# A decoder block on 8 cores: twelve of the modulation's weight blocks taken as dot products on VectorE

## What was changed

The blocks 8 to 19 of the modulation leave TensorE. Their weights are stored transposed on the host, so that a partition holds the 1,024 weights of one output; `c` is loaded once as a bf16 row in every partition (`CROW`), and VectorE takes each output column as one `scalar_tensor_tensor` of 1,024 elements with an accumulated sum, two per block. They stand at the end of VectorE's chunks 1 to 7: one block in chunk 1, two in each of 2 to 6, one in 7. The bias is added once for all twelve blocks. The ring's order of loads moves with them, and the ring's slots of these blocks come free by VectorE.

```diff
@@ -44,7 +44,8 @@
 
 EARLY = [(0, 0), (0, 1), (1, 0), (1, 1), (2, 0), (2, 1), (3, 0)]
 FIRST = (7, 0, 1, 2, 3, 4, 5, 6, 8)
-ADA_AT = [(8, 9), (10, 11), (12, 13), (14, 15), (16, 17), (18, 19), (), ()]
+ADA_AT = [(), (8,), (9, 10), (11, 12), (13, 14), (15, 16), (17, 18), (19,)]
+ROWS = range(8, 20)
 
 C_GPRE1, C_GPOST1, C_GPRE2, C_GPOST2 = 0, 8, 16, 24
 C_BADA = 32
@@ -112,7 +113,7 @@
 
 def batch(j):
 
-    return next(js for js in ((0, 1, 2, 3), (4,), (5,), (6,), (7,), *ADA_AT, (20,), (21,), (22,), (23,)) if j in js)
+    return next(js for js in ((0, 1, 2, 3), (4,), (5,), (6,), (7,), (20,), (21,), (22,), (23,)) if j in js)
 
 
 def whole(c, n):
@@ -149,6 +150,7 @@
           "w_down": dram("w_down", [16, 128, 1408])}
     dr["w_fold"] = nc.dram_tensor("w_fold", [4, 128, 2048], BF16, kind="Internal").ap()
     xT = dram("xT", [NG, 128, 16 + NCH * NT])
+    crow_d = dram("crow", [128, D])
     prm_d = dram("prm", [128, NPRM + 5 * CW])
     xrow = dram("xrow", [128, NTOK * D])
     rsd = nc.dram_tensor("rsd", [1, 128 * NTOK], F32, kind="Internal").ap()
@@ -263,6 +265,7 @@
         ACC = [area(SA, 12336 * s + 8224, NM) for s in range(2)]
 
         SIGB = [area(SA, 24672 + 1368 * s, 342) for s in range(4)]
+        CROW, DOTS = area(SA, 24672, D, BF16), [area(SA, 26720 + 2048 * v, D, BF16) for v in range(2)]
         TMPB = [area(SA, 30144 + 1368 * s, 342) for s in range(2)]
         OS = [area(SA, 10944 * s, NCH * 342) for s in range(2)]
 
@@ -328,6 +331,7 @@
         FEA, FED = sem("ff_act"), sem("ff_dve")
         BM = sem("tmpb")
         SQP = sem("sq_pairs")
+        CRL, RD = sem("crow"), sem("row_dots")
         GT3 = sem("gated")
         XTL = [sem(f"xtok{s}") for s in range(3)]
         XTA = sem("xtok_mean")
@@ -608,9 +612,6 @@
                     if c >= 1:
                         for n in range(NTILE):
                             proj("UB", g, c - 1, n, XM)
-                    if c < NCH and g == 0:
-                        for j in ADA_AT[c]:
-                            ada(j)
 
                 proj("ZB", g, 0, 0, XM)
                 proj("ZB", g, 1, 0, XM)
@@ -744,6 +745,8 @@
             def sig_b(g, n, c):
                 i = n * NCH + c
                 e.wait_ge(*FULL.at("zb", g, n, c))
+                if g == 0 and i == 0:
+                    e.wait_ge(*RD.at("ada", ROWS[-1], 1))
                 if i >= 4:
                     e.wait_ge(*BM.at("bo", g, (i - 4) // NCH, (i - 4) % NCH))
                 w = wide(n, XM)
@@ -1126,6 +1129,16 @@
                 e.tensor_tensor(MOD[:, lo:hi], bank("ada", j)[:, 0:hi - lo], PRM[:, C_BADA + lo:C_BADA + hi],
                                 ALU.add).then_inc(*CT.on("ada", j))
 
+            def row_dots(j):
+
+                e.wait_ge(*WL[slot["ada", j]].at(("ada", j)))
+                for mm in range(2):
+                    k = 2 * j + mm
+                    if j > ROWS[0]:
+                        e.wait_ge(*RD.at("ada", j - 1, mm))
+                    e.scalar_tensor_tensor(DOTS[mm][:, :], RING[slot["ada", j]][:, D * mm:D * mm + D], 1.0, CROW[:, :],
+                                           ALU.mult, ALU.mult, accum_out=MOD[:, k:k + 1]).then_inc(*RD.on("ada", j, mm))
+
             taken = [0]
 
             def window_sums(g, c, k=None):
@@ -1427,10 +1440,17 @@
                             e.wait_ge(*FULL.at("ub", g, cc, n))
                             e.tensor_tensor(q(cc, n), bank("ub", g, cc, n)[:, 0:wide(n, XM)],
                                             part(ACC[cc % 2], n, XM), ALU.mult).then_inc(*QE.on("ub", g, cc, n))
-                    if c < NCH and g == 0 and ADA_AT[c]:
-                        ada(ADA_AT[c][-1])
+                    if c < NCH and g == 0:
+                        for j in ADA_AT[c]:
+                            if j == ROWS[0]:
+                                e.wait_ge(*CRL.at())
+                            row_dots(j)
                 if g == 0:
-                    e.wait_ge(*CT.at("ada", 19))
+                    lo, hi = 2 * ROWS[0], 2 * ROWS[-1] + 2
+                    e.wait_ge(*RD.at("ada", ROWS[-1], 1))
+                    e.tensor_tensor(MOD[:, lo:hi], MOD[:, lo:hi], PRM[:, C_BADA + lo:C_BADA + hi],
+                                    ALU.add).then_inc(*CT.on("rows"))
+                    e.wait_ge(*CT.at("rows"))
                     e.tensor_tensor(DER[:, 8:16], MOD[:, 16:24], PRM[:, C_GPOST1:C_GPOST1 + 8],
                                     ALU.mult).then_inc(*DERS.on(1))
                     e.scalar_tensor_tensor(DER[:, 16:24], MOD[:, 32:40], 1.0, PRM[:, C_GPRE2:C_GPRE2 + 8], ALU.add,
@@ -1522,7 +1542,10 @@
                     return
                 if i >= NSLOT:
                     old = plan[i - NSLOT][0]
-                    e.wait_ge(*FULL.at(*final_group(old)))
+                    if old[0] == "ada" and old[1] in ROWS:
+                        e.wait_ge(*RD.at("ada", old[1], 1))
+                    else:
+                        e.wait_ge(*FULL.at(*final_group(old)))
                     if old[0:2] == ("P", 0):
                         e.wait_ge(*WST[old[2]].at())
                 if wname == "w_fold":
@@ -1559,6 +1582,10 @@
 
             for i in range(NSLOT, len(plan)):
                 last = plan[i - NSLOT][0]
+                if plan[i][0] == ("UX", 0, 1):
+                    e.wait_ge(*HA.at(1, 0, 2))
+                    e.wait_ge(*HD.at(1, 0, 2))
+                    e.dma_start(out=CROW[:, :], in_=crow_d).then_inc(*CRL.on(by=16))
                 if last[0] == "ZB" and last[2] == 0:
                     pair_sums(2, last[1], 0)
                 if last[0] == "BO" and last[2] == 0:
@@ -1655,6 +1682,15 @@
     return np.ascontiguousarray(w.reshape(k, 128, n, cols).transpose(2, 1, 0, 3).reshape(n, 128, k * cols))
 
 
+def _dots(w, rows):
+
+    out = _blocks(w, 256)
+    for j in rows:
+        t = np.asarray(w, np.float32)[:, 256 * j:256 * j + 256].T
+        out[j] = t.reshape(2, 128, D).transpose(1, 0, 2).reshape(128, 2 * D)
+    return out
+
+
 def _host_inputs(inputs):
     x = np.asarray(inputs["x"], np.float32)
     c = np.asarray(inputs["c"], np.float32)
@@ -1672,7 +1708,7 @@
     prm[:, C_FB:C_FB + 44] = _cols(inputs["ffn_conv_b"][0], 44)
     wdn = np.asarray(inputs["w_down"], np.float32)[0].reshape(2, 11, 128, NCH, 128)
     shared = {
-        "w_ada": _blocks(inputs["w_ada"][0], 256),
+        "w_ada": _dots(inputs["w_ada"][0], ROWS),
         "w_in": _blocks(np.asarray(inputs["w_in"], np.float32)[0][:, D:], 256),
         "w_pT": _blocks(np.asarray(inputs["w_in"], np.float32)[0][:, :D].T.reshape(4, 256, D)
                         .transpose(1, 0, 2).reshape(256, 4 * D), D),
@@ -1708,6 +1744,7 @@
         xrow[:NT] = x[b, t0 + GT - HALO:t0 + GT - HALO + NT, :]
         m["xrow"] = xrow.reshape(128, NTOK * D)
         m["xT"] = xT
+        m["crow"] = np.repeat(c[b:b + 1], 128, axis=0)
         m["prm"] = prm.copy()
         m["prm"][:, NPRM:] = tab.reshape(128, 5 * CW)
         in_maps.append(m)
```

## What the kernel has to compute

```python
def reference(x, c, ...):                       # x (2, 8192, 1024), c (2, 1024)
    mod = c @ w_ada[l] + b_ada[l]               # w_ada 1024 x 6144
    sh1, sc1, gt1, sh2, sc2, gt2 = [m[:, None, :] for m in jnp.split(mod, N_MOD, axis=-1)]

    h = rmsnorm(x, g_pre_mix[l]) * (1.0 + sc1) + sh1
    u_pool, u_x, u_b, u_c, z_a, z_b = split(h @ w_in[l])
    pg = causal_multiscale_pool(u_pool)
    y_a = jnp.einsum('bsgc,gcd->bsgd', pg, w_pool[l]).reshape(bsz, s, d) * pool_scale[l]
    y_b = (u_b * causal_dwconv(u_c * u_x, conv_w[l], conv_b[l])) @ w_bout[l]
    merged = jax.nn.sigmoid(z_a) * y_a + jax.nn.sigmoid(z_b) * y_b
    x = x + gt1 * rmsnorm(merged @ w_o[l], g_post_mix[l])

    h = rmsnorm(x, g_pre_ffn[l]) * (1.0 + sc2) + sh2
    up = causal_dwconv(h @ w_up[l], ffn_conv_w[l], ffn_conv_b[l])
    gate, val = jnp.split(up, 2, axis=-1)
    ff = (jax.nn.gelu(gate, approximate=True) * val) @ w_down[l]
    x = x + gt2 * rmsnorm(ff, g_post_ffn[l])
    return x
```

## The kernel as it stood

| what | value |
|---|---|
| time, median of 3 runs | 989.5 us (988.55 to 990.63) |
| the profiled execution's own time | 988.66 us |
| its span, slowest core | 987.0 us |
| spans of the cores | 985.3 to 987.0 us |
| PE busy | 956.8 us (97%) |
| DVE busy | 676.9 us (69%) |
| ACT busy | 532.5 us (54%) |
| POOL busy | 115.7 us (12%) |

### Its profile

How to read it: one execution, slowest core, us unless ns; L and a number is a source line. 1 busy time by engine, 2 the same in 40 slices (tenths; PEclk the granted TensorE clock), 3 DMA queues, 4 the chain that set the end, 5 groups by cost and what they waited for, 6 DMA issues and landing times.

```text
span 987.0 us, 19733 instructions; the slowest of 8 cores (985.3 to 987.0 us)
## 1 busy us (share of the span) xinstructions
PE 956.8 (97%) x7018; PEld 645.8 (65%) x7018; DVE 676.9 (69%) x974; ACT 532.5 (54%) x979; POOL 115.7 (12%) x186
## 2 busy tenths in 40 slices
PE   4899999999999999999999999999999999999996
PEld 3576666666666666666666666666666666666676
DVE  4489644576865998995389754553685599899345
ACT  3464222135687987882354332213578788887134
POOL 3102111110221011001110000001022100000010
PEclk9899999999999999999999999999999999999999
DMA  9999999951774785435969994450186474432306
GB/s 199 197 189 184 170 165 165 177 171 22 113 123 57 115 121 71 62 49 118 227 110 169 211 240 67 64 87 1 22 127 109 68 108 63 60 52 38 45 17 155
DMA packets 30751, 111.27 MB, mean 113 GB/s; under 512 B 3344, under 2 KB 5776, under 8 KB 29120
## 3 DMA queue, kind: packets, MB, share of 16 engines
q0 software_dynamic: 24256, 85.74, 55.0%
q1 hardware_dynamic: 6400, 24.27, 8.4%
HBM read 178.68 MB, written 10.49 MB: 192 GB/s over the span
## 4 chain that ended last, share of the span: by engine, by line
PE 87%; DMA 5%; DVE 3%; issue 2%; ACT 2%; POOL 0%; DVEq 0%; ACTq 0%; SPq 0%; POOLq 0%
PE ps L388 74%; PE ps L501 11%; DMA ring<-w_ada 3%; DMA aS<-xT 2%; DVE aT L1097 1%; PE ps L449 1%; PE ps L398 1%; DVE aS L1222 1%; PE ps L465 0%; ACT aG L762 0%; ACT L694 0%; ACT aT L694 0%; ACT aH L707 0%; DVE aX L1226 0%; POOL ring L1530 0%
## 5 line engine op out<-in xcount | busy, mean ns | idle before, releaser
L388 PE MATMUL ps<-aH,ring 128*128 128x342 bf16 (+2 forms) x4360 | 646.2, 308 | 2.0 <-ACT aS L762 1.1
L388 PEld LDWEIGHTS ps<-aH,ring 128*128 128x128 bf16 x4360 | 421.4, 97 | 214.6 <-issue 3.4
L501 PE MATMUL ps<-aG,ring 128*128 128x342 bf16 (+2 forms) x1166 | 154.4, 294 | 0.0
L501 PEld LDWEIGHTS ps<-aG,ring 128*128 128x128 bf16 x1166 | 108.5, 97 | 45.1
L388 PE MATMUL ps<-aG,ring 128*128 128x342 bf16 x768 | 118.7, 307 | 0.0
L388 PEld LDWEIGHTS ps<-aG,ring 128*128 128x128 bf16 x768 | 74.1, 97 | 37.8 <-issue 0.6
L762 ACT ACTIVATE aS<-ps 128x342 f32<-128x342 f32 x156 | 62.4, 454 | 29.6 <-PE ps L388 29.1
L1411 DVE TENSOR_TENSOR aS<-ps,aS 128x342 f32<-128x342 f32 (+1 forms) x48 | 24.6, 515 | 59.5 <-PE ps L388 59.5
L750 ACT ACTIVATE aS<-ps 128x342 f32<-128x342 f32 x48 | 21.3, 456 | 69.2 <-PE ps L388 69.1
L762 ACT ACTIVATE aG<-ps 128x342 f32<-128x342 f32 x108 | 44.4, 458 | 22.2 <-PE ps L388 22.0
L1222 DVE TENSOR_TENSOR aS<-aS,aT 128x342 f32<-128x342 f32 (+1 forms) x88 | 44.0, 507 | 16.8 <-ACT aT L697 16.6
(11 more groups left out here) (115 smaller groups left out, 950.4 us busy)
## 6 DMA issues: line engine op xcount, KB each, us to landing
ring<-w_up POOLq DMA_DIRECT2D x44, 512.0 KB, 9.3
ring<-w_in POOLq DMA_DIRECT2D x40, 512.0 KB, 13.2
ring<-w_ada POOLq DMA_DIRECT2D x24, 512.0 KB, 16.1
ring<-w_down POOLq DMA_DIRECT2D x32, 352.0 KB, 5.2
aS<-xrow SPq DMA_DIRECT2D x9, 512.0 KB, 5.4
yT<-aX SPq DMA_DIRECT2D x3, 1368.0 KB, 15.5
ring<-w_bout POOLq DMA_DIRECT2D x8, 512.0 KB, 9.4
ring<-w_o POOLq DMA_DIRECT2D x8, 512.0 KB, 9.6
```

Source lines behind the costliest of these rows:

```text
L388: m = e.matmul(ps[:, 0:cols], l, r, start=i == 0, stop=i == len(pairs) - 1)
L501: m = e.matmul(ps[:, 0:wide(n, XO)], wd(g, c, f), gb(f, n), start=f == 0, stop=f == NFF - 1)
```

## Timing with the edit

New time over old: 1.0022, so close to no change.

The changed kernel took 991.48 us (median of 18 runs), the kernel before 989.26 us beside it. The ratio is 1.0022, 95% interval 1.0014 to 1.0029, so the change costs about 2.2 us. The forecast was 991.5. In some executions of either kernel the cores of one die ran at a lower clock and the time was longer; the ratios and their intervals leave these out, the medians do not.

What follows compares the result with a forecast made beforehand. The prediction took TensorE to bound the convolution stage, with VectorE falling behind it after the change: -4.7 us of matmuls, +6.3 of lag and +0.7 in the last chunk gave +2.3 us, forecast as 991.5 us, range 985.0 to 995.5.

Steps and rivals of the forecast that it cites:

- TensorE bounds the stage, and taking matmuls away is worth their time: Convolution stage: TensorE's waits there are only its matmuls; removing six groups at 0.78 us takes 4.7 us off the path.
- VectorE's chain per chunk is longer than TensorE's, and the lag adds up over the chunks until the output projection: Convolution stage: VectorE's 11.8 us per chunk against TensorE's 10.52; five chunks lag 6.3 us, due at the output projection.
- The dot costs 1.25 us, the chunk 11.8 us, and the lag 7.0 us in all: VectorE's chunk: dots estimated from the 1,026-element tap row, 5.0 us per four; lag 6.3 us plus 0.7 in the last chunk.
- After the wait the work runs on as before: Output projection: TensorE has no idle time afterwards to hide the lag; no term was given for slower matmuls.
- Five chunks at 11.8 - 10.52: Chunks where VectorE falls behind TensorE: 5 x 1.3 = 6.3 us of lag, the first part hidden by PSUM's banks.
- two dots of 2.5 us over a slack of 1.5: Last chunk: two dots ahead of the products, 2.5 us, use up 1.5 us of slack and cost about 0.7 more.
- +2.3: Whole kernel: the forecast's net change in us, summed as -4.7 + 6.3 + 0.7, a loss.
- The strongest other way: VectorE's dots: bf16 takes about half the float32 time, chunk 9.3 us, all 4.7 us kept, 984.8 us; faster given 0.25.
- The loads do not bound: Loads of the moved weights: same bytes plus one small row tile, so they should not bound; no time added.

## Looking back

### Why the time came out as forecast, and which steps were off

The main cause of the measured 2.2 us: TensorE lost about as much to one wait for VectorE as it was relieved of, and the wait dropped its clock. The removed one-column matmuls were worth 4.80 us on TensorE's path (the distance from the convolution stage's first product on VectorE to the output projection fell from 86.13 to 81.33 us once VectorE kept up), the wait gave back 4.9 us (86.26; the profile shows 4.76 of it as idle, since the pipelined matmuls ahead of the wait end some 0.17 us after the next could have begun), and the half clock after it cost another 2.2 us (median of the cores). With matmuls of ones in the wait the ratio to the kernel before was 1.0000 (0.9989 to 1.0011) in place of 1.0022 (1.0014 to 1.0029), with the useful matmuls late by the same to 0.1 us: what is lost net is the clock's share.

- **TensorE bounds the stage, and taking matmuls away is worth their time.** Right. 4.7 us were forecast, 4.80 measured. With dots of 8 elements, which keep every load and semaphore of the change, TensorE no longer waited and the kernel took 986.76 us, ratio 0.9965 (0.9954 to 0.9976).
- **VectorE's chain per chunk is longer than TensorE's, and the lag adds up over the chunks until the output projection.** Right, and the reason for the wait. The chain is a length with a wait in it: three products and the 1.5 us for ScalarE, 2.86 us together, the taps 2.60, three products 1.27, four dots 4.58, together 11.31 us, against 10.47 for TensorE. Five chunks make 5 x 0.84 = 4.2 us, and the last chunk, with two dots ahead of its last products, the rest of the 4.9, about 0.7. Until then TensorE had no wait in the stage, as forecast. With 928 of 1,024 elements per dot the wait fell to 2.55 us, 0.1 us for each of the 22 dots that stand in these chunks. With one block's dots moved into the wait for ScalarE, and nothing left out, the wait vanished and the kernel took 985.24 us, ratio 0.9955 (0.9940 to 0.9970): the busy sum of VectorE is not what bounded, the chain was.
- **The dot costs 1.25 us, the chunk 11.8 us, and the lag 7.0 us in all.** This term was mis-sized. A dot takes 1.145 us from start to start, since reading the accumulator (0.08 us) starts together with the next dot, and the three products after the taps advance the chain 1.27 us and not 1.35. That makes 0.5 us less per chunk, and the lag 4.9 us in place of 7.0, a miss of 2.1 us toward a smaller loss. That reading the accumulator is an instruction of its own is also what the Trainium skill has, "VectorE: DVE Perf Modes", section "Two Vector instructions with no wait between them"; this trace agrees, with 24 such instructions. Each starts together with the instruction after it, so they add nothing to the chain here.
- **After the wait the work runs on as before.** The prediction took this for granted without a reason, and it is where the sum went wrong the other way. For 3 to 6 us after the wait the granted clock was 0.50, that is 1.2 GHz, and groups of 8 matmuls started up to 2.28 us apart in place of 1.16. It cost 1.46 to 2.77 us per core. The Trainium skill, "TensorE: Matmul & The Clock Gate", Part 1, says that the throttled state is the default and that activity releases it, so an idle TensorE falls back to it. By that rule TensorE is slow after the wait and fast if it is kept active, and the traces agree on both: half clock on all eight cores after 4.75 us of idleness, and full clock with matmuls of ones in the same stretch. After a wait of 2.55 us the clock fell on six cores of eight.
- The two misses, 2.1 and 2.2 us, are of opposite sign, so the forecast of 991.5 met the measured 991.48 by luck. The sum has slips besides. Five chunks at 11.8 - 10.52 are 6.4 us and not 6.3, two dots of 2.5 us over a slack of 1.5 are 1.0 and not 0.7, so its own terms give +2.7 in place of +2.3; and +2.3 on 989.5 is 991.8 and not 991.5. With the dots sized rightly and the clock left out, the sum would have been -4.8 + 4.9 = +0.1 us, no change: that the kernel became slower is the clock's doing.
- **The strongest other way: bf16 operands halve the dot.** It did not come: 1.22 us for 1,024 elements of bf16 against 1.28 to 1.29 for the float32 taps of 1,024 and 1,026 elements.
- **The loads do not bound.** Right: TensorE has no wait for a load from 60 to 300 us on the slowest core after the change, and with short dots the moved loads and later slots left the stage at its shortest.

### What to carry to other kernels

Before moving work to an engine with idle time, add up that engine's chain per iteration with its waits in it, and compare it with the bound engine's period; VectorE was busy 5.5 of 11.3 us per chunk here, and 4.6 us of dots did not fit, although the sum, 10.1 us, is below TensorE's 10.47. If it is over, put the moved work into a wait of the chain, not behind it: the same dots at another place gave a ratio of 0.9955 instead of 1.0022. And price a wait of TensorE as the wait plus the slow matmuls after it; where the wait can't be avoided, matmuls of ones in it kept the full clock here.

### What the runs showed of the hardware

- After a wait of 4.75 us, TensorE's granted clock was 0.50 on all eight cores, for 1.5 to 2.8 us of lost time. After one of 2.55 us it fell on six cores, for 1.63 to 1.67 us, and stayed at full on two in the same execution. On some cores it fell only after the matmuls had resumed.
- A `scalar_tensor_tensor` of bf16 operands with an accumulated sum took 1.22 us for 1,024 elements, 1.145 from start to start, and 0.16 us for 8 elements; its separate reading of the accumulator, 0.08 us, starts with the next instruction behind a dot of 1,024.
